# Splitting the constant loads of a two-branch decoder layer into an early and a late group on two DMA queues

## Chip, cores and metric

The kernel runs on the 8 cores of one Trainium2 chip. Each core handles one prompt sequence and an eighth of the sample tokens, with no exchange between cores. The metric is the device time of one execution in microseconds (us), that of the slowest core. TensorE (PE), VectorE (DVE), ScalarE (ACT), GpSimd (POOL) and SyncE (SP) each run their own instruction list in order and meet through semaphores; SP and ACT also issue the DMAs, each on a queue of its own.

## What is computed

One decoder layer with two head groups that read one normalised input through one projection:

```python
h = _rms_norm(x, norm_g)
proj = jnp.einsum('bld,de->ble', h, w_in)
q, f, i, z_a, u, v, z_b = jnp.split(proj, splits, axis=-1)
forget = lbr + (1.0 - lbr) * jax.nn.sigmoid(f)        # lbr from lb_logits
o_a, s_new = _hgrn2_chunked(silu(q), log(forget), 1 - forget, i, s0)
o_a = _rms_norm(o_a, hgrn_norm_g) * silu(z_a)
v_n = _layer_norm(gelu(v), sgu_ln_g, sgu_ln_b)
o_b = gelu(u) * _chunk_spatial_mix(v_n, w_s, b_s) * silu(z_b)
out = x + jnp.einsum('ble,ed->bld', concatenate([o_a, o_b]), w_out)
y = _rms_norm(out, final_norm_g)
```

The outputs are y for the prompt (8 x 2048 x 1024) and for the sample (128 x 8 x 1024), the new recurrent states, and the normalised v rows of the last chunk.

## The kernel before

**Tiles and rounds.** A core's prompt is 16 tiles of 128 tokens (two make one macro tile, 256 tokens); its sample share is one tile of 128 tokens, number 16. Rounds go over the macro tiles in the order 0, sample, 1, 2 up to 7. In each round three generators are interleaved step by step: `gen_proj` (the seven projections of this macro tile), the head work `gen_Hf` and `gen_Hb` of the macro tile before, and `gen_xn`, which loads, normalises and transposes the x tiles of the next one. In the first round there is no head work, and `gen_xn` handles the sample tile: its load `xin<-xs` is the generator's first step and ACT's square of it (L500) the second.

**Order on an engine.** `S.op` and `S.dma` append to an engine's list in the order in which the program calls them, with the waits that follow from the buffers named in `reads` and `writes`. An engine or queue waits in order: what stands behind a waiting instruction waits too.

**Weights.** `load_w` (L433 to L445) loads a 128 x 512 float32 piece of a weight on SP into one of 15 staging slots and converts it to bf16, every odd one on ACT (L445) and every even one on DVE (L439; L443 and L437 for `w_out`). `w_in` is 56 pieces (7 groups of 8, first F, then Q), `w_out` 16. Slots 0 and 1 are halves of `xres[0]`, slots 2 and 3 halves of `xres[1]`, with one buffer record each: slot 1's load waits until slot 0 has landed and been converted, slot 3's for slot 2. The conversions scale by `ngc` (`norm_g`), the first load on SP. All 56 pieces of `w_in` are issued and converted, in program order, ahead of the first round's projections; `ensure_w` does nothing the second time.

**The start.** ACT issues the x tiles 0 and 1, then two groups of constants. `ld_consts` (15 loads, semaphore `const`, record `Bconst`) brings the identities `idb` and `idf`, masks, the scan resets `resetP` and `resetS`, the norm rows, and w_s into `res[0]`; `ld_cols` (8 loads, `const2`, `Bcols`) brings `lbl` (the lower-bound logits), `ghn`, `gln`, `Z8` (written in `C_S`) and `bsrowS` (in `res[1]`). Both groups have `Bres[1]` among their writes, so the second waits for the first to land. After the conversions come six small operations on `lncol` (five on DVE, one on ACT) that make the lower-bound columns of `lbl`; the first readers of them are `kk` (L583) and the logarithm (L586) in the first round.

**The readers.** `idb` is read by PE's transposes of x (L513), `resetP` by the scan (L594). `setup_wprep`, behind the first round, reads w_s, `idf`, `maskPf`, `R8`, `BDf`, `Z8` and the bias rows and prepares the spatial matrices; the head work of later rounds reads the masks, `mcol`, `ghn`, `gln` and the norm rows.

Of the kernel before, what the change touches and what calls it, by code (L numbers as in the profile page):

```python
# [200 lines left out]
def build_nc():  # L201
# [39 lines left out]
    with ExitStack() as es:  # L241
# [288 lines left out]
        def gen_proj(m, first=False):  # L530
# [62 lines left out]
            if prompt:  # L593
                S.op("dve", lambda e: e.tensor_tensor_scan(bb[:].rearrange("p h t -> p (h t)"), resetP[:], Tt[:].rearrange("p h t -> p (h t)"),  # L594
                                                          0.0, ALU.mult, ALU.add), reads=BT + [Bconst], writes=Bbb)
                bb4 = bb[:].rearrange("p h (j t) -> p h j t", j=2)
                S.op("dve", lambda e: e.tensor_copy(rcol[:], bb4[:, :, :, 63]), reads=Bbb, writes=[Brcol])
            else:
                for h in range(4):
                    S.op("dve", lambda e, h=h: e.tensor_tensor_scan(bbv[:, h, :], resetS[:], Tv[:, h, :], 0.0, ALU.mult, ALU.add),  # L600
                         reads=BT + [Bconst], writes=Bbb)

# [42 lines left out]
            for j, n in enumerate(tiles):  # L645
# [57 lines left out]
        def gen_Hf(n):  # L703
# [20 lines left out]
            def mm_s(e):  # L724
                last = None
                for h in range(4):
# [6 lines left out]
            S.op("dve", lambda e: e.copy_predicated(sTm[sti][:], (maskS if sample else maskP)[:], banks[3][:]),  # L733
                 reads=[BK[3], Bconst], writes=[BsTm[sti]])
            pb = banks[5][:, 256:512].bitcast(BF16)
# [37 lines left out]
            else:  # L773
# [13 lines left out]
                for q in range(16):  # L787
                    sbi, cbi, ubank = q % 3, q % 2, (5 if q % 2 == 0 else 3)
                    if q + 1 < 16:
                        ld_s0(q + 1)  # L790
                    S.op("act", lambda e, sbi=sbi, cbi=cbi: e.activation(s0b[cbi][:], s0buf[sbi][:], AF.Copy), reads=[Bs0buf[sbi]], writes=[Bs0b[cbi]])
                    S.op("dve", lambda e, q=q, cbi=cbi: e.tensor_scalar(KhTm[cbi][:], KhT[tb][:], mcol[:, q:q + 1], None, ALU.mult),
                         reads=[BKhT[tb], Bconst], writes=[BKhTm[cbi]])

# [27 lines left out]
                def tr_o(e):  # L822
# [3 lines left out]
                    return last  # L826
                S.op("pe", tr_o, reads=[BoT, Bconst], writes=[BK[ob]])
                yield
# [20 lines left out]
            for h in range(4):  # L849
                S.op("dve", lambda e, h=h: e.scalar_tensor_tensor(t1[tb][:, hs(h)], banks[3][:, hs(h)], gln[:, h:h + 1], Cc[:, hs(h)], ALU.mult, ALU.add),  # L850
                     reads=[BK[3], Bcols, BW], writes=[Bt1[tb]])
            S.op("pool", lambda e: e.tensor_tensor(Pm[tb][:].rearrange("p (h t) -> p h t", h=4), guv[:, :, sl], szbv[:, :, sl], ALU.mult),
# [5 lines left out]
        def gen_Hb(n):  # L858
# [17 lines left out]
            for h in range(4):  # L876
                S.op("dve", lambda e, h=h: e.scalar_tensor_tensor(mixT[tb][:, h, :], pb5[:, hs(h)], ghn[:, h:h + 1], szav[:, h, sl], ALU.mult, ALU.mult),  # L877
                     reads=[BK[7], Bcols] + (Bsza[mb] if sample else [Bsza[mb][h // 2]]), writes=[BmixA[tb]])
            yield
# [17 lines left out]
            S.op("act", lambda e: e.activation(res[tb][:], res[tb][:], AF.Copy, scale=rsf[tb][:]), reads=[Bres[tb], Brsf[tb]], writes=[Bres[tb]])  # L897
            S.op("pool", lambda e: e.tensor_tensor(res[tb][:], res[tb][:], gf_bc[:], ALU.mult), reads=[Bres[tb], Bconst], writes=[Bres[tb]])  # L898
# [33 lines left out]
        for g in g_x0:  # L932
            next(g)
        def ld_consts(e, sem):
# [12 lines left out]
            d(g_bc[:], ln_g.partition_broadcast(128))  # L947
            d(b_bc[:], ln_b.partition_broadcast(128))
            d(bsrow, b_s.rearrange("h t -> (h t)").unsqueeze(0))
            d(maskPf_sc, c_maskPf)  # L950
            d(res[0][:, 0:512].rearrange("p (h s) -> p h s", h=4), w_s.rearrange("h t s -> t h s"))
        NCONST = 15
        S.dma("act", sem_c, ld_consts, writes=[Bconst, Bres[0], Bres[1], BS, BKhT[0]], n=NCONST)

        def ld_cols(e, sem):
            def d(o, i):
                e.dma_start(out=o, in_=i, allow_slow_non_contiguous=True).then_inc(sem, 16)
            d(lbl[:], lb_logits.rearrange("r (h k) -> k r h", k=128))
            d(ghn[:], hgrn_g.rearrange("(h v) -> v h", v=128))
            d(gln[:], ln_g.rearrange("(h e) -> e h", e=128))  # L960
            for h in range(4):
                d(Z8[:, h, :].rearrange("t (j s) -> t j s", j=16), w_s[h, 0:8, 0:8].unsqueeze(1).broadcast_to([8, 16, 8]))
            d(bsrowS.rearrange("o (h j t) -> o h j t", h=4, j=16), b_s[:, 0:8].unsqueeze(1).broadcast_to([4, 16, 8]).unsqueeze(0))
        S.dma("act", sem_c2, ld_cols, writes=[Bcols, Bres[1], BW], n=8)

        ensure_w(W_ORDER[0])
        ensure_w(W_ORDER[1])
        for g in g_x0:
            run(g)
        for g in W_ORDER[2:]:  # L970
            ensure_w(g)
        S.op("dve", lambda e: e.tensor_tensor(lncol[:, :, 0], lbl[:, 0, :], lbl[:, 1, :], ALU.subtract), reads=[Bcols], writes=[Bcols])
        S.op("act", lambda e: e.activation(lncol[:, :, 1], lncol[:, :, 0], AF.Tanh, scale=0.5), reads=[Bcols], writes=[Bcols])
        S.op("dve", lambda e: e.tensor_scalar(lncol[:, :, 3], lncol[:, :, 1], -0.25, 0.25, ALU.mult, ALU.add), reads=[Bcols], writes=[Bcols])
        S.op("dve", lambda e: e.tensor_scalar(lncol[:, :, 2], lncol[:, :, 1], 0.25, -0.25, ALU.mult, ALU.add), reads=[Bcols], writes=[Bcols])
        S.op("dve", lambda e: e.tensor_scalar(lncol[:, :, 0], lncol[:, :, 1], -0.25, 0.25, ALU.mult, ALU.add), reads=[Bcols], writes=[Bcols])
        S.op("dve", lambda e: e.tensor_scalar(lncol[:, :, 1], lncol[:, :, 1], 0.25, 0.75, ALU.mult, ALU.add), reads=[Bcols], writes=[Bcols])

        def setup_wprep():
# [6 lines left out]
            def w_tr(e):  # L986
# [3 lines left out]
                return last  # L990
            S.op("pe", w_tr, reads=[Bconst, Bres[0]], writes=[BK[3]])
            for h in range(4):
# [4 lines left out]
            def w_tile(e):  # L997
# [3 lines left out]
                return last  # L1001
            S.op("pe", w_tile, reads=[Bcols, Bconst, BW], writes=[BK[4]])
            for h in range(4):
                S.op("dve", lambda e, h=h: e.tensor_tensor(WbdT32[:, 128 * h:128 * h + 128], banks[4][:, 128 * h:128 * h + 128], BDf[:], ALU.mult),
                     reads=[BK[4], Bconst], writes=[Bres[1]])
            S.op("dve", lambda e: e.tensor_copy(WbdTb[:], WbdT32), reads=[Bres[1]], writes=[BW])

            def c_mm(e, Wsrc, brow, bank):
# [5 lines left out]
                return last  # L1014
            S.op("pe", lambda e: c_mm(e, WcT32, bsrow, banks[5]), reads=[Bres[0], Bconst, BS, Bmh], writes=[BK[5]])
            S.op("act", lambda e: e.activation(C_P[:], banks[5][:], AF.Copy), reads=[BK[5]], writes=[BW])
            S.op("pe", lambda e: c_mm(e, WbdT32, bsrowS, banks[6]), reads=[Bres[1], Bconst, Bmh], writes=[BK[6]])
            S.op("act", lambda e: e.activation(C_S[:], banks[6][:], AF.Copy), reads=[BK[6]], writes=[BW])
# [108 lines left out]
```

## Time and profile before

| | |
|---|---|
| median of 2 runs | 697.17 us (696.93 to 697.41) |
| the profiled execution | 693.61 us |
| span of its slowest core | 692.1 us (all cores 680.1 to 692.1) |
| PE / DVE / ACT / POOL busy | 57% / 42% / 39% / 29% of the span |
| chain that ended last | PE 23%, DVE 19%, issue 15%, ACT 13%, DMA 13%, POOL 10%, queues of SP, ACT, DVE and POOL 8% |
| DMA | 57.40 MB, mean 83 GB/s |

The profile is of one execution on its slowest core; times count from the start of that core's span. A timeline row gives the start, the length, the engine (a q behind it: its instruction queue, which issues a DMA), the line, the operation, what is written and read, and in brackets how long the engine had been idle and what ended it. No engine is busy for more than 57% of the span, so the time is decided by waits, and those differ from stage to stage.

### The profile page before, as it was taken

To read this page: it belongs to the slowest core of one execution; us is meant where nothing else is said; L and a number is where in the kernel's file an instruction comes from. 1 tells how busy PE (TensorE), PEld (TensorE's weight loads), DVE (VectorE), ACT (ScalarE), POOL (GpSimd) and SP (SyncE) were. 2 spreads that over 40 slices of the span, in tenths; PEclk is the share of its full clock that TensorE was granted. 3 is DMA by queue.
4 is the path that set the end of the run, shared out by engine and by line. 5 is a ranking of instruction groups with operands and counts; after the bars stand their busy time and mean duration, and the time that the engine had idled before them with its cause. 6 is when DMAs were issued, how large, how long until landed. Compare 5 with 4: busy or idle time off the path is not lost.

```text
span 692.1 us, 9236 instructions; the slowest of 8 cores (680.1 to 692.1 us)
## 1 busy us (share of the span) xinstructions
PE 396.6 (57%) x2832; PEld 261.5 (38%) x2832; DVE 293.7 (42%) x637; ACT 273.3 (39%) x510; POOL 201.9 (29%) x191
## 2 busy tenths in 40 slices
PE   0004008319648653449759759849858867964543
PEld 0003007117525532228427426626625634731221
DVE  0022213221466434546356365464465465545441
ACT  0142227311724452226616716624733742641321
POOL 1020001400343060012542542543363263063243
PEclk9998559855878975669979969978988988996777
DMA  6455670070002423542012012112011111001211
GB/s 172 99 179 197 227 234 25 15 274 1 2 30 81 119 62 97 147 126 89 32 61 92 32 63 91 31 62 92 31 61 52 56 42 37 31 30 47 90 47 62
DMA packets 41494, 57.40 MB, mean 83 GB/s; under 512 B 6877, under 2 KB 24933, under 8 KB 41446
## 3 DMA queue, kind: packets, MB, share of 16 engines
q1 hardware_dynamic: 36176, 53.75, 23.7%
q10 hardware_dynamic: 5270, 3.06, 1.9%
q8 instruction: 24, 0.39, 0.2%
q14 instruction: 24, 0.20, 0.1%
HBM read 42.91 MB, written 13.89 MB: 82 GB/s over the span
## 4 chain that ended last, share of the span: by engine, by line
PE 23%; DVE 19%; issue 15%; ACT 13%; DMA 13%; POOL 10%; SPq 4%; ACTq 2%; DVEq 1%; POOLq 1%
PE bank L888 9%; PE bank L555 7%; DMA ss_o<-s0buf 4%; DMA xres<-w_in 3%; SPq L433 3%; DVE mixT L877 3%; POOL Qt L631 2%; POOL Kt L636 2%; POOL Kh L637 2%; DVE vrs L665 2%; DVE kk L583 2%; ACT Tt L586 2%; POOL rso L490 2%; ACT mixT L894 2%; DVE bb L594 2%
## 5 line engine op out<-in xcount | busy, mean ns | idle before, releaser
L555 PE MATMUL bank<-hT,w_in_sb 128*128 128x256 bf16 (+1 forms) x1440 | 167.8, 278 | 44.9 <-ACT Tt L579 42.5
L555 PEld LDWEIGHTS bank<-hT,w_in_sb 128*128 128x128 bf16 x1440 | 139.9, 103 | 66.4 <-issue 46.0
L888 PE MATMUL bank<-w_out_sb,mixT 128*128 128x512 bf16 x272 | 86.7, 484 | 46.7 <-DVE t L850 39.2
L888 PEld LDWEIGHTS bank<-w_out_sb,mixT 128*128 128x128 bf16 x272 | 31.7, 119 | 93.0 <-issue 79.9
L894 ACT ACTIVATE mixT<-res 128x1024 bf16<-128x1024 f32 x17 | 17.9, 1054 | 106.2 <-DVE res L891 104.1
L891 DVE TENSOR_TENSOR res<-bank,xres 128x512 f32<-128x512 f32 x34 | 23.5, 692 | 68.8 <-PE bank L888 68.4
L501 POOL TENSOR_SCALAR rsx<-ssx 128x1 f32<-128x1 f32 x17 | 3.3, 193 | 163.9 <-ACT xn L500 163.4
L513 PE MATMUL bank<-idb,xn 128*128 128x128 bf16 x136 | 12.0, 239 | 62.2 <-POOL xn L503 50.3
L898 POOL TENSOR_TENSOR res<-res,gf_bc 128x1024 f32<-128x1024 f32 x17 | 39.9, 2350 | 14.4 <-ACT res L897 14.4
L668 ACT ACTIVATE vhat<-gv,vrs 128x512 bf16<-128x512 f32 x17 | 13.8, 812 | 71.6 <-DVE vrs L665 55.7
L653 PE MATMUL bank<-w_in_sb,hT 128*128 128x512 bf16 x136 | 36.7, 418 | 8.3 <-ACT gu L642 8.3
L689 PE MATMUL bank<-w_in_sb,hT 128*128 128x512 bf16 x136 | 41.1, 467 | 0.0
L810 DVE SCALAR_TENSOR_TENSOR s0buf<-s0buf,dcolS,bank 128x128 f32<-128x128 f32 x64 | 22.2, 347 | 42.1 <-PE bank L806 33.2
L766 DVE SCALAR_TENSOR_TENSOR Sst<-Sst,dcol,bank 128x128 f32<-128x128 f32 x64 | 22.2, 347 | 29.5 <-PE bank L762 24.5
L513 PEld LDWEIGHTS bank<-idb,xn 128*128 128x128 bf16 x136 | 9.6, 107 | 65.6 <-issue 65.2
L631 POOL TENSOR_TENSOR Qt<-qs,E 128x1024 bf16<-128x1024 bf16 (+1 forms) x9 | 18.3, 2028 | 48.9 <-ACT E L621 48.9
L490 POOL TENSOR_TENSOR rso<-rso,mhalf 128x4 f32<-128x4 f32 x17 | 17.4, 1024 | 49.9 <-DVE rso L489 49.9
L490 POOL TENSOR_TENSOR rsf<-rsf,mhalf 128x1 f32<-128x1 f32 x17 | 9.2, 544 | 74.9 <-DVE rsf L489 74.9
L854 POOL TENSOR_TENSOR mixT<-t,Pm 128x512 bf16<-128x512 bf16 x17 | 19.6, 1151 | 37.4 <-DVE t L850 37.0
L754 PE MATMUL bank<-Spb,Qt 128*128 128x128 bf16 x64 | 11.6, 259 | 27.9 <-DVE Spb L747 27.8
L662 POOL TENSOR_TENSOR vrs<-vrs,mhalf 128x1 f32<-128x1 f32 x17 | 9.2, 544 | 60.3 <-DVE vrs L661 60.3
L877 DVE SCALAR_TENSOR_TENSOR mixT<-bank,ghn,sza 128x128 bf16<-128x128 bf16 x68 | 23.8, 349 | 6.0 <-DVE mixT L877 0.5
(146 smaller groups left out, 740.6 us busy)
## 6 DMA issues: line engine op xcount, KB each, us to landing
xres<-xp SPq DMA_DIRECT2D x16, 512.0 KB, 3.4
yp<-res SPq DMA_DIRECT2D x16, 512.0 KB, 2.9
xin<-xp SPq DMA_DIRECT2D x14, 512.0 KB, 4.3
xres<-w_in SPq DMA_DIRECT2D x16, 256.0 KB, 3.6
s0buf<-s SPq DMA_DIRECT2D x16, 256.0 KB, 3.2
ss_o<-s0buf SPq DMA_DIRECT2D x16, 256.0 KB, 3.1
s0buf<-w_in SPq DMA_DIRECT2D x12, 256.0 KB, 5.0
mixT<-w_in SPq DMA_DIRECT2D x6, 256.0 KB, 7.0
```

Of the source, the lines that this page charges most:

```text
L490: S.op("pool", lambda e: e.tensor_tensor(dst, dst, mhalf[:, 0:width], ALU.pow), reads=[Bdst, Bmh], writes=[Bdst])
L555: last = e.matmul(banks[bk][:, bl * NT:(bl + 1) * NT], w_in_sb[:, c, col0:col0 + 128], hTm[:, c, 0:NT], start=(c == 0), stop=(c == 7))
L631: S.op("pool", lambda e: e.tensor_tensor(f2(Qv), f2(qsv), f2(E1v), ALU.mult), reads=Bqs + BE1, writes=[BQt[mb]])
L653: last = e.matmul(banks[bk][:], hTm[:, c, 128 * j:128 * j + 128], w_in_sb[:, c, 512 * G_V:512 * G_V + 512], start=(c == 0), stop=(c == 7))
L689: last = e.matmul(banks[bk][:], hTm[:, c, 128 * j:128 * j + 128], w_in_sb[:, c, 512 * G_I:512 * G_I + 512], start=(c == 0), stop=(c == 7))
L766: S.op("dve", lambda e, h=h: e.scalar_tensor_tensor(Sst[:, hs(h)], Sst[:, hs(h)], dcol[mb][:, h, j:j + 1], banks[5][:, hs(h)], ALU.mult, A ...
L810: S.op("dve", lambda e, h=h, q=q, sbi=sbi, ubank=ubank: e.scalar_tensor_tensor(s0buf[sbi][:, hs(h)], s0buf[sbi][:, hs(h)], dcolS[:, h, q:q ...
L877: S.op("dve", lambda e, h=h: e.scalar_tensor_tensor(mixT[tb][:, h, :], pb5[:, hs(h)], ghn[:, h:h + 1], szav[:, h, sl], ALU.mult, ALU.mult) ...
L888: last = e.matmul(banks[bko][:], mixT[tb][:, c, :], w_out_sb[:, c, 512 * hf:512 * hf + 512], start=(c == 0), stop=(c == 7))
L891: S.op("dve", lambda e, hf=hf, bko=bko: e.tensor_tensor(res[tb][:, 512 * hf:512 * hf + 512], banks[bko][:], xres[tb][:, 512 * hf:512 * hf ...
L894: S.op("act", lambda e: e.activation(mixT[tb][:].rearrange("p c t -> p (c t)"), res[tb][:], AF.Square, accum_out=ssf[tb][:]), reads=[Bres[ ...
L898: S.op("pool", lambda e: e.tensor_tensor(res[tb][:], res[tb][:], gf_bc[:], ALU.mult), reads=[Bres[tb], Bconst], writes=[Bres[tb]])
```

## The change

The constants are split in three. `idb`, `resetP` and `lbl` form a new group `ld_urgent`, which ACT issues behind the x tiles on the semaphore `const3`; `Bconst` and `Bcols` now stand for these three alone. The other 13 of `ld_consts` and the other 7 of `ld_cols` are issued by SP, after all 56 loads of `w_in`, under the new records `Bc2` and `Bc3`, which are added to the reads of every later reader. The six `lncol` operations move to the place between the conversions of the groups F and Q, with the two x tiles' normalisation, and those of the other five groups.

```diff
+        Bc2, Bc3 = Buf("const_late"), Buf("cols_late")
+        sem_c3 = S.dmasem("const3")
+
+        def ld_urgent(e, sem):
+            e.dma_start(out=idb[:], in_=c_idb).then_inc(sem, 16)
+            e.dma_start(out=resetP[:], in_=c_resetP).then_inc(sem, 16)
+            e.dma_start(out=lbl[:], in_=lb_logits.rearrange("r (h k) -> k r h", k=128), allow_slow_non_contiguous=True).then_inc(sem, 16)
+        S.dma("act", sem_c3, ld_urgent, writes=[Bconst, Bcols], n=3)
+        ensure_w(W_ORDER[0])
+        ensure_w(W_ORDER[1])
+        for g in g_x0:
+            run(g)
+        S.op("dve", lambda e: e.tensor_tensor(lncol[:, :, 0], lbl[:, 0, :], lbl[:, 1, :], ALU.subtract), reads=[Bcols], writes=[Bcols])
...
+        for g in W_ORDER[2:]:
+            ensure_w(g)
         def ld_consts(e, sem):
             def d(o, i):
                 e.dma_start(out=o, in_=i).then_inc(sem, 16)
-            d(idb[:], c_idb)
             d(idf[:], c_idf)
...
-            d(resetP[:], c_resetP)
...
-        NCONST = 15
-        S.dma("act", sem_c, ld_consts, writes=[Bconst, Bres[0], Bres[1], BS, BKhT[0]], n=NCONST)
+        NCONST = 13
+        S.dma("sp", sem_c, ld_consts, writes=[Bc2, Bres[0], Bres[1], BS, BKhT[0]], n=NCONST)
...
-            d(lbl[:], lb_logits.rearrange("r (h k) -> k r h", k=128))
...
-        S.dma("act", sem_c2, ld_cols, writes=[Bcols, Bres[1], BW], n=8)
-
-        ensure_w(W_ORDER[0])
-        ensure_w(W_ORDER[1])
-        for g in g_x0:
-            run(g)
-        for g in W_ORDER[2:]:
-            ensure_w(g)
...
+        S.dma("sp", sem_c2, ld_cols, writes=[Bc3, Bres[1], BW], n=7)
```

On ACT, at the start of the program, these rows stood ahead of and at the first conversion before (the last load of the first group, the second group, L445; `xres` is a staging slot, `dma_const` the landing of the first group):

```order
L936 DMA res<-w_s 128x4x128
L957 DMA lbl<-lb_logits 128x8x1 [waits dma_const]
L957 DMA ghn<-hgrn_g 128x4x1
L957 DMA gln<-ln_g 128x4x1
L957 DMA C_S<-w_s 8x16x8 x4
L957 DMA res<-b_s 1x64x8
L445 ACTIVATE w_in_sb<-xres,ngc 128x512 [waits dma_wstg0,dma_const0]
```

And these are all that stand ahead of it, and at it, now:

```order
L498 DMA xin<-xp 128x1024 x2
L938 DMA idb<-c_idb 128x128
L939 DMA resetP<-c_resetP 128x1024
L940 DMA lbl<-lb_logits 128x8x1
L445 ACTIVATE w_in_sb<-xres,ngc 128x512 [waits dma_wstg0,dma_const0]
L445 ACTIVATE w_in_sb<-xres,ngc 128x512 [waits dma_wstg2]
```

Twenty DMAs and the wait `dma_const` have gone from ACT's queue.

On SP the difference lies between the last loads of `w_in` and the load of the sample tile, `xin<-xs` (the last rows of the 13 and all of the second group):

```order
 L433 DMA sza<-w_in 128x512 [waits dma_wstg10,eng_act]
+L957 DMA idf<-c_idf 128x128
...
+L957 DMA res<-w_s 128x4x128
+L976 DMA ghn<-hgrn_g 128x4x1 [waits dma_const]
+L976 DMA gln<-ln_g 128x4x1
+L976 DMA C_S<-w_s 8x16x8 x4
+L976 DMA res<-b_s 1x64x8
 L498 DMA xin<-xs 128x1024 [waits dma_xin0,eng_pool]
 L433 DMA gu<-w_out 128x512 [waits dma_wstg11]
```

Twenty DMAs and one wait (`dma_const`) have moved in front of the sample tile's load and of the first loads of `w_out`.

On ACT, around the same tile (L579 are F's two tanh evictions, L500 the square of the sample tile, behind which the logarithms L586 follow):

```order
 L445 ACTIVATE w_in_sb<-Qt,ngc 128x512 [waits dma_wstg7]
 L445 ACTIVATE w_in_sb<-Kh,ngc 128x512 [waits dma_wstg9]
-L973 ACTIVATE lncol<-lncol 128x4 [waits eng_dve]
 L579 ACTIVATE Tt<-bank 128x512 [waits eng_pe] x2
 L500 ACTIVATE xn,ssx<-xin 128x1024 [waits dma_xin0,eng_act,eng_pool]
```

The `lncol` row has moved forward; the square stands where it stood, between the tanh evictions and the logarithms.

## Rows read from the trace of the kernel before

**Rows 1.** The spans of the cores, slowest core:

```profile
core 2: 692.1 us, clock 0.806
```

**Rows 2.** Timeline of the first 26 us, ACT and its queue (start, length):

```profile
2.01 0.45 ACTq L936 DMA_DIRECT2D idb<-c_idb  x1
...
11.47 2.60 ACTq L936 DMA_DIRECT2D res<-w_s  x1
19.29 0.39 ACTq L957 DMA_DIRECT2D lbl<-lb_logits  x1
...
22.48 0.76 ACTq L957 DMA_DIRECT2D res<-b_s  x1
23.38 1.28 ACT L445 ACT_TABLE_LOAD   x1 [23.38 <-issue]
24.68 0.72 ACT L445 ACTIVATE w_in_sb<-xres,ngc 128x512 bf16<-128x512 f32 x1
```

**Rows 3.** Line 433 on SP from 1.4 to 2 us, core 2:

```profile
L433 SPq DMA_DIRECT2D xres<-w_in x1: 591/591/591, 1.6 to 1.6; - x1
...
DMA to landing us min/median/max: 10.0/10.0/10.0
```

**Rows 4.** Windows (us; engines' busy time, then PEclk, DMA share, GB/s):

```profile
8.00:18.00 10.00, 0.00 (x0) 0.00 (x0) 0.00 (x0) 0.00 (x0) 0.00 (x0) 1.00 0.90 228
18.00:26.00 8.00, 0.00 (x0) 0.00 (x0) 0.00 (x0) 2.00 (x2) 0.00 (x0) 1.00 0.22 16
64.00:66.00 2.00, 0.00 (x0) 0.00 (x0) 0.96 (x2) 0.74 (x2) 0.00 (x0) 0.92 1.02 383
100.00:102.00 2.00, 0.00 (x0) 0.00 (x0) 0.60 (x2) 1.09 (x2) 0.00 (x0) 0.50 1.04 413
106.00:108.00 2.00, 2.00 (x17) 1.68 (x16) 0.00 (x0) 1.99 (x5) 1.35 (x2) 0.84 0.01 4
```

**Rows 5.** Timeline at the end of the weight stream:

```profile
95.56 0.45 SPq L433 DMA_DIRECT2D sza<-w_in  x1
96.15 0.55 SPq L498 DMA_DIRECT2D xin<-xs  x1
...
102.31 0.48 DVE L439 TENSOR_SCALAR w_in_sb<-sza,ngc 128x512 bf16<-128x512 f32 x1 [0.86 <-DMA sza<-w_in]
102.72 0.16 DVE L972 TENSOR_TENSOR lncol<-lbl 128x4 f32<-128x4 f32 x1
...
103.08 1.07 ACT L579 ACTIVATE Tt<-bank 128x512 f32<-128x512 f32 x2
...
104.04 1.06 ACT L500 ACTIVATE xn<-xin 128x1024 bf16<-128x1024 f32 x1
...
104.40 1.38 DVE L583 TENSOR_SCALAR kk<-Tt,lncol 128x256 bf16<-128x256 f32 x4
```

**Rows 6.** The same load as in Rows 3, core 1:

```profile
DMA to landing us min/median/max: 7.3/7.3/7.3
```

**Rows 7.** Timeline, a table load of ACT that follows a wait:

```profile
173.80 1.28 ACT L586 ACT_TABLE_LOAD   x1 [0.69 <-DVE kk L583]
```

**Rows 8.** DMA issues: what, queue, count, KB each, median us to landing:

```profile
xin<-xp SPq DMA_DIRECT2D x14, 512.0 KB, 4.3
...
gf_bc<-fin_g ACTq DMA_DIRECT2D x1, 512.0 KB
xin<-xs SPq DMA_DIRECT2D x1, 512.0 KB, 7.4
```

**Rows 9.** Line 783 (state loads, same shape as w_s), issue ns min/median/max:

```profile
L783 SPq DMA_DIRECT2D s0buf<-s x16: 367/368/537, 221.9 to 298.2; - x16
```

**Rows 10.** Timeline, PE alone:

```profile
53.41 8.04 PE L555 MATMUL bank<-hT,w_in_sb 128*128 128x256 bf16 x48 [1.05 <-DVE hT L517]
...
103.92 4.97 PE L555 MATMUL bank<-hT,w_in_sb 128*128 128x256 bf16 x32 [42.46 <-ACT Tt L579]
...
111.22 8.89 PE L555 MATMUL bank<-hT,w_in_sb 128*128 128x256 bf16 x80
```

**Rows 11.** Timeline, ACT's first conversion of `w_out`:

```profile
132.95 0.61 ACT L443 ACTIVATE w_out_sb<-gu 128x512 bf16<-128x512 f32 x1
```

More of the change, by code:

```diff
@@ L600, in gen_proj @@
                     S.op("dve", lambda e, h=h: e.tensor_tensor_scan(bbv[:, h, :], resetS[:], Tv[:, h, :], 0.0, ALU.mult, ALU.add),
-                         reads=BT + [Bconst], writes=Bbb)
+                         reads=BT + [Bconst, Bc2, Bc3], writes=Bbb)
             def ev_za(bp, src, Bsrc):
@@ L733, in gen_Hf @@
             S.op("dve", lambda e: e.copy_predicated(sTm[sti][:], (maskS if sample else maskP)[:], banks[3][:]),
-                 reads=[BK[3], Bconst], writes=[BsTm[sti]])
+                 reads=[BK[3], Bconst, Bc2, Bc3], writes=[BsTm[sti]])
             pb = banks[5][:, 256:512].bitcast(BF16)
@@ L792, in gen_Hf @@
                     S.op("dve", lambda e, q=q, cbi=cbi: e.tensor_scalar(KhTm[cbi][:], KhT[tb][:], mcol[:, q:q + 1], None, ALU.mult),
-                         reads=[BKhT[tb], Bconst], writes=[BKhTm[cbi]])
+                         reads=[BKhT[tb], Bconst, Bc2, Bc3], writes=[BKhTm[cbi]])
                     def mm_q(e, q=q, cbi=cbi):
@@ L826, in tr_o @@
                     return last
-                S.op("pe", tr_o, reads=[BoT, Bconst], writes=[BK[ob]])
+                S.op("pe", tr_o, reads=[BoT, Bconst, Bc2, Bc3], writes=[BK[ob]])
                 yield
@@ L850, in gen_Hf @@
                 S.op("dve", lambda e, h=h: e.scalar_tensor_tensor(t1[tb][:, hs(h)], banks[3][:, hs(h)], gln[:, h:h + 1], Cc[:, hs(h)], ALU.mult, ALU.add),
-                     reads=[BK[3], Bcols, BW], writes=[Bt1[tb]])
+                     reads=[BK[3], Bcols, Bc2, Bc3, BW], writes=[Bt1[tb]])
             S.op("pool", lambda e: e.tensor_tensor(Pm[tb][:].rearrange("p (h t) -> p h t", h=4), guv[:, :, sl], szbv[:, :, sl], ALU.mult),
@@ L877, in gen_Hb @@
                 S.op("dve", lambda e, h=h: e.scalar_tensor_tensor(mixT[tb][:, h, :], pb5[:, hs(h)], ghn[:, h:h + 1], szav[:, h, sl], ALU.mult, ALU.mult),
-                     reads=[BK[7], Bcols] + (Bsza[mb] if sample else [Bsza[mb][h // 2]]), writes=[BmixA[tb]])
+                     reads=[BK[7], Bcols, Bc2, Bc3] + (Bsza[mb] if sample else [Bsza[mb][h // 2]]), writes=[BmixA[tb]])
             yield
@@ L897, in gen_Hb @@
             S.op("act", lambda e: e.activation(res[tb][:], res[tb][:], AF.Copy, scale=rsf[tb][:]), reads=[Bres[tb], Brsf[tb]], writes=[Bres[tb]])
-            S.op("pool", lambda e: e.tensor_tensor(res[tb][:], res[tb][:], gf_bc[:], ALU.mult), reads=[Bres[tb], Bconst], writes=[Bres[tb]])
+            S.op("pool", lambda e: e.tensor_tensor(res[tb][:], res[tb][:], gf_bc[:], ALU.mult), reads=[Bres[tb], Bconst, Bc2, Bc3], writes=[Bres[tb]])
             pend_st.append(lambda: out_events.append(S.dma(STQ, sem_y[tb], lambda e, sem: e.dma_start(out=dsty, in_=res[tb][:]).then_inc(sem, 16), reads=[Bres[tb]])))
@@ L933, in build_nc @@
             next(g)
+        Bc2, Bc3 = Buf("const_late"), Buf("cols_late")
[10 more added lines that the diff above has]
+        S.op("dve", lambda e: e.tensor_tensor(lncol[:, :, 0], lbl[:, 0, :], lbl[:, 1, :], ALU.subtract), reads=[Bcols], writes=[Bcols])
+        S.op("act", lambda e: e.activation(lncol[:, :, 1], lncol[:, :, 0], AF.Tanh, scale=0.5), reads=[Bcols], writes=[Bcols])
+        S.op("dve", lambda e: e.tensor_scalar(lncol[:, :, 3], lncol[:, :, 1], -0.25, 0.25, ALU.mult, ALU.add), reads=[Bcols], writes=[Bcols])
+        S.op("dve", lambda e: e.tensor_scalar(lncol[:, :, 2], lncol[:, :, 1], 0.25, -0.25, ALU.mult, ALU.add), reads=[Bcols], writes=[Bcols])
+        S.op("dve", lambda e: e.tensor_scalar(lncol[:, :, 0], lncol[:, :, 1], -0.25, 0.25, ALU.mult, ALU.add), reads=[Bcols], writes=[Bcols])
+        S.op("dve", lambda e: e.tensor_scalar(lncol[:, :, 1], lncol[:, :, 1], 0.25, 0.75, ALU.mult, ALU.add), reads=[Bcols], writes=[Bcols])
+        for g in W_ORDER[2:]:
+            ensure_w(g)
         def ld_consts(e, sem):
@@ L990, in w_tr @@
                 return last
-            S.op("pe", w_tr, reads=[Bconst, Bres[0]], writes=[BK[3]])
+            S.op("pe", w_tr, reads=[Bconst, Bc2, Bc3, Bres[0]], writes=[BK[3]])
             for h in range(4):
@@ L1001, in w_tile @@
                 return last
-            S.op("pe", w_tile, reads=[Bcols, Bconst, BW], writes=[BK[4]])
+            S.op("pe", w_tile, reads=[Bcols, Bconst, Bc2, Bc3, BW], writes=[BK[4]])
             for h in range(4):
                 S.op("dve", lambda e, h=h: e.tensor_tensor(WbdT32[:, 128 * h:128 * h + 128], banks[4][:, 128 * h:128 * h + 128], BDf[:], ALU.mult),
-                     reads=[BK[4], Bconst], writes=[Bres[1]])
+                     reads=[BK[4], Bconst, Bc2, Bc3], writes=[Bres[1]])
             S.op("dve", lambda e: e.tensor_copy(WbdTb[:], WbdT32), reads=[Bres[1]], writes=[BW])
@@ L1014, in c_mm @@
                 return last
-            S.op("pe", lambda e: c_mm(e, WcT32, bsrow, banks[5]), reads=[Bres[0], Bconst, BS, Bmh], writes=[BK[5]])
+            S.op("pe", lambda e: c_mm(e, WcT32, bsrow, banks[5]), reads=[Bres[0], Bconst, Bc2, Bc3, BS, Bmh], writes=[BK[5]])
             S.op("act", lambda e: e.activation(C_P[:], banks[5][:], AF.Copy), reads=[BK[5]], writes=[BW])
-            S.op("pe", lambda e: c_mm(e, WbdT32, bsrowS, banks[6]), reads=[Bres[1], Bconst, Bmh], writes=[BK[6]])
+            S.op("pe", lambda e: c_mm(e, WbdT32, bsrowS, banks[6]), reads=[Bres[1], Bconst, Bc2, Bc3, Bmh], writes=[BK[6]])
             S.op("act", lambda e: e.activation(C_S[:], banks[6][:], AF.Copy), reads=[BK[6]], writes=[BW])
```

10 lines of the change are left out of this document (2 added, 8 removed).

## Prediction

> **What bounds the kernel now.** I read four views in this order: the spans of the cores, the timeline of the first 26 us, the timeline around 100 us, and the windows of DMA rate and TensorE clock. The slowest core is core 2 with 692.1 us [rows 1]; its execution took 693.61 us, and the median of the two runs shown is 697.17 us. My sum is made against 693.61 and then carried to 697.17, which is 3.56 higher, by adding the same difference.
>
> The reader is to see two places. The first is the start. ACT issues 15 constant loads and is done with the issuing of the last one at 11.47 + 2.60 = 14.07 us; then it stands still until 19.29, because the second group writes part of `res[1]` as the first group does and so waits for the whole first group to land. It issues eight more loads, and only at 23.38 does it load its function table and at 24.68 convert the first piece of weight [rows 2]. That piece, loaded on SP from 1.56 us, had landed 10.0 us after its issue, at 11.6 [rows 3]. So ACT's queue, not the memory, sets the start: from 18 to 26 us the DMA engines are busy 0.22 of the time and move 16 GB/s [rows 4]. All later weight loads hang on this first conversion, because slot 1 shares a buffer with slot 0 and SP waits in order.
>
> The second place is the end of the weight stream. At 95.56 SP issues the last `w_in` load, at 96.15 the sample tile (`xin<-xs`), at 102.31 DVE converts the last piece, at 103.08 ACT takes F's two tanh evictions and at 104.04 the square of the sample tile [rows 5]. That square stands in ACT's order ahead of everything else of the first round: four logarithms, q, za, zb, u, v. Nothing of the first round goes on without it, and the sample tile's load stands on SP behind whatever is put there. What is left of the program follows the first round in a chain without outside appointments, so a shift of this square passes to the end one to one.
>
> **Step 1, ACT's start.** ACT now issues the two x tiles and three loads, some 3.5 us of work, and then waits for slot 0. How soon slot 0 lands with the other loads gone from the start no row shows. Core 2's 10.0 us stands at one end and core 1's 7.3 at the other [rows 3, 6]; I take the middle, 8.65, so it lands at 1.56 + 8.65 = 10.2. Where a table load and a wait meet, the table load comes after the wait: ACT sat idle on a DVE result first and loaded the table then [rows 7]. So the 1.28 us of the table is not hidden, and 23.38 becomes 10.2: 13.2 us earlier (ends 23.38 - 11.56 = 11.8 and 23.38 - 8.9 = 14.5).
>
> Here a rule of the Trainium skill speaks against the change. Its page "DMA: Bandwidth & Descriptors", section "Issuing engines are not separate DMA queues", says that DMAs of all issuing engines run on the same 16 DMA engines and interleave, and that spreading them over queues saves only the sequencer's time, usually small beside the transfer. Whether it was the shared engines or the queue that held the start is what decides: the row shows ACT's queue held for over 20 us, 5 of them waiting [rows 2], with the engines nearly idle at the end of it [rows 4], which is more than the rule's word "small" allows. By the rule alone step 1 would be worth nothing; by the rows it is worth 13.2 us.
>
> **Step 2, the lower-bound columns.** The six small `lncol` operations now stand between the two parts of the weight conversions. On DVE they took from 102.72 to the next operation at 104.40, 1.68 us [rows 5]. Before slot 2's conversion they hold SP, which waits on that conversion for slot 3: the stream loses 1.7 us (end: nothing). What they gave back at their old place is nothing, since the square, not the tanh, goes last there. The stream is thus 13.2 - 1.7 = 11.5 us earlier (ends 10.1 and 14.5).
>
> **Step 3, SP's new work.** SP is free for the constants at 96.15 - 11.5 = 84.65. Twenty loads now stand ahead of the sample tile, and the second group still waits for the first: same shared `res[1]`. Three parts:
> The thirteen of the first group. Weight pieces are still in flight; before, from 96.15 to the last conversion at 102.31 is 6.2 us [rows 5]. By their shapes the 13 loads are 1,646 KB, 1.69 MB (the largest is `gf_bc`, 512 KB [rows 8]). The mean rate while constants flowed, 8 to 18 us, was 228 GB/s [rows 4], which gives 7.4 us. Together 13.6. Low end: 413 GB/s, the best rate of the weight stream [rows 4], 4.1 us, together 10.3. High end: what the first group took before, from its first issue at 2.01 to the release at 19.29, 17.3 us [rows 2]. The issuing itself is no longer than that: 13 at 0.37 us [rows 9] are 4.8, and ACT's whole group needed 12.1, from 2.01 to 14.07.
> The seven of the second group: from 19.68, when `lbl` had been issued, to 22.48 + 0.76 = 23.24, 3.5 us [rows 2] (low: 7 at 0.37 [rows 9], 2.6).
> The sample tile's landing: 4.3 us, the median of the same 512 KB load on SP; it took 7.4 with weights in flight [rows 8], the high end.
> Sum: 13.6 + 3.5 + 4.3 = 21.4 us, ends 17.2 and 28.2. The tile lands at 84.65 + 21.4 = 106.05, and the square starts at 106.1, where it started at 104.04: 2.1 us later. The ends are 96.15 - 14.5 + 17.2 = 98.85, 5.2 earlier, and 96.15 - 10.1 + 28.2 = 114.25, 10.2 later. The gain of the start is paid back almost whole: ACT will finish the last conversions about 11 us earlier and then wait some 14 us for the sample tile.
>
> **Step 4, TensorE behind that wait.** PE runs 32 matmuls after the tanh, then has the sample tile's transposes in its order and stands still. Before, it went on after a short pause. PE's first burst ended at 61.45 [rows 10]; it then idled, and the granted clock was 0.92 on the mean of 64 to 66 and 0.50 from 100 to 102 [rows 4], that is, it fell from 2.4 to 1.2 GHz. Now PE idles for some 14 us between the burst and the transposes, so I count on the same fall. A burst of 32 that began at 1.2 GHz took 4.97 us, with the clock rising in 106 to 108; 80 that followed took 8.89, that is 3.56 for 32 [rows 4, 10]. The difference, 1.4 us, is paid once more, and here it is on the path, because ACT takes each za and zb eviction as PE delivers it. Ends: nothing, if the clock holds; or the 48 matmuls of the last za and the zb evictions at the rate of 32 in 4.97, which is 7.5 against 5.3, so 2.2.
>
> **What costs nothing, and under what cover.** The identity, `resetP` and `lbl` are issued by 3.5 us, and even the first of their readers comes behind 14 weight pieces. The late constants land near 98 us; their first reader on PE stands behind the first round's matmuls, of which the 80 from 111.22 alone end at 120.1 [rows 10], over 20 us of cover; without it PE would wait in order. The first five `w_out` loads now follow the sample tile near 103 us; ACT converts the first at 132.95 [rows 11]; if they were later than that, the prompt's first round would wait for them. The added waits are on events long past by then.
>
> **Sum.** 693.61 + 2.1 + 1.4 = 697.1 us against the profiled execution; carried to the median, 697.17 + 3.5 = 700.7 us. Bounds: -5.2 + 0 and 10.2 + 2.2 on 697.17, so 692.0 to 709.6.
>
> **Rivals.** A measurement of this kernel can tell about 2% from no change, 13.9 us.
> First, the constants flow fast and the gain survives in part. For it speaks that a load of w_s's shape is issued in 0.37 us on SP [rows 9], against 2.60 on ACT [rows 2]. With all low ends the time is 692.0. To be faster by 2% the tile would have to land at 104.04 - 13.9 = 90.1, 5.5 us after the first constant is issued, and twenty issues at 0.37 us take 7.4 already.
> Second, the constants are slower than before: small rows behind the last weights in one queue, and the wait of the second group in between. With the high ends the time is 709.6. With step 4 as it is it passes 2% where the square is 12.5 us later instead of 2.1, that is, where the sum of step 3 reaches 21.4 + 10.4 = 31.8 us.
> Third, slower by one mechanism: the weight stream is no earlier, because the transfers and not ACT's queue set it, while SP's 21.4 us are paid in full. The tile lands at 96.15 + 21.4 = 117.55, 13.5 later, with step 4 14.9, so 712.1 us, slower by 2.1%. It decides if the stream gains less than 1 us. The DMA engines' 16 GB/s from 18 to 26 us [rows 4] speaks against it. The section of the Trainium skill named in step 1 would have it so.
>
> **How the numbers follow.** My forecast, the repayment to within a few microseconds (694 to 706), 0.72; first rival below 694, 0.12, of it 0.02 under 683.2; second, above 706, 0.12, of it 0.03 over 711.1; third, 0.04, all but 0.01 of it over 711.1. The range 692 to 709 leaves out most of the third and part of the first two, under 0.2. So faster 0.02, same 0.92, slower 0.06.
>
> **What would show it.** Right: ACT's first conversion near 11.5 us; F's tanh near 91; then an idle ACT until the sample tile's load, issued near 102, releases the square near 106; PE's transposes after it at clock 0.5; all of the rest as before. Step 1 is wrong if the first conversion comes after 14 us; step 3 if SP's wait for the first constant group ends much before 95 or after 102; step 4 if the clock is 1.0 at the transposes. The whole is wrong if the square does not wait for the sample tile.

## Result and the profile after

| | before | after |
|---|---|---|
| median | 696.92 us (693.07 to 699.54, 13 runs) | 702.07 us (699.23 to 707.97, 14 runs) |
| ratio, with its 95% interval | | 1.0083 (1.0059 to 1.0107) |
| span of the slowest core in the profile | 692.1 us (core 2) | 699.3 us (core 1) |
| busy PE / DVE / ACT / POOL | 57 / 42 / 39 / 29% | 57 / 42 / 39 / 29% |

The change makes the kernel 0.8% slower: inside the forecast range (692 to 709 us) and 1.4 us above the forecast of 700.7. It is real, since the interval excludes 1, but below the 2% that were called a change. Medians and ratios, here and below, leave out the few executions in which one die ran at a lower granted clock and clearly longer.

First the start on ACT's queue, where [rows 2] stood before (timeline of the slowest core, start and length in us):

```profile
3.96 0.55 ACTq L940 DMA_DIRECT2D lbl<-lb_logits  x1
10.62 1.28 ACT L445 ACT_TABLE_LOAD   x1 [10.62 <-DMA xres<-w_in]
11.92 0.72 ACT L445 ACTIVATE w_in_sb<-xres,ngc 128x512 bf16<-128x512 f32 x1
```

ACT now waits for the first piece of weight and for nothing else; the table load comes after that wait, and the first conversion is at 11.92 instead of 24.68. Then the end of the weight stream, where [rows 5] stood (the same core; SP's queue, ACT and PE):

```profile
88.27 0.57 SPq L433 DMA_DIRECT2D sza<-w_in  x1
88.90 0.64 SPq L957 DMA_DIRECT2D idf<-c_idf  x1
...
95.62 0.45 SPq L957 DMA_DIRECT2D res<-w_s  x1
...
96.68 1.07 ACT L579 ACTIVATE Tt<-bank 128x512 f32<-128x512 f32 x2
...
97.51 5.38 PE L555 MATMUL bank<-hT,w_in_sb 128*128 128x256 bf16 x32 [47.90 <-ACT Tt L579]
102.18 0.38 SPq L976 DMA_DIRECT2D ghn<-hgrn_g  x1
...
106.10 0.37 SPq L498 DMA_DIRECT2D xin<-xs  x1
...
111.68 1.06 ACT L500 ACTIVATE xn<-xin 128x1024 bf16<-128x1024 f32 x1 [13.94 <-DMA xin<-xs]
...
118.27 1.01 PE L513 MATMUL bank<-idb,xn 128*128 128x128 bf16 x8 [15.38 <-ACT qs L590]
...
119.08 10.11 PE L555 MATMUL bank<-hT,w_in_sb 128*128 128x256 bf16 x80
```

SP is done with the weights at 88.90 and then needs 17.2 us until it may issue the sample tile: 7.2 us of issuing, 6.1 us of standing still for the landing of the first group (96.07 to 102.18), 3.9 us for the second group. ACT has F's tanh evictions behind it by 97.7 and stands idle for 13.94 us until that tile has landed. What the start won is waited away here.

Which core is slowest differs between the two executions (before, the cores' spans lay between 680.1 and 692.1), so sizes below are means over the timelines of the eight cores, each of one execution:

| mean of 8 cores, us | before | after | with the sample tile first |
|---|---|---|---|
| ACT's first conversion | 24.4 | 11.1 | 11.1 |
| SP done with `w_in` | 94.9 | 86.6 | 85.7 |
| from there to the sample tile's issue | 0 | 17.5 | 0 |
| its issue to the square on ACT | 7.2 | 4.3 | 7.4 |
| square on ACT | 102.1 | 108.4 | 93.1 |
| square to the first exponential's table load | 13.3 | 15.2 | 13.3 |
| first `w_out` conversion | 131.0 | 139.2 | 122.0 |

### The profile page after: what moved, and what is told of

Read it like the earlier page. It is cut to its first block, busy times and chain, and to the rows that moved or that the text cites. A ratio compares the mean times of both kernels' runs of the same rounds, so it can differ in the third digit from the quotient of the medians.

```text
span 699.3 us, 9241 instructions; the slowest of 8 cores (687.6 to 699.3 us)
## 1 busy us (share of the span) xinstructions
PE 395.5 (57%) x2832; PEld 261.5 (37%) x2832; DVE 292.8 (42%) x637; ACT 273.5 (39%) x510; POOL 201.2 (29%) x191
## 4 chain that ended last, share of the span: by engine, by line
PE 22%; DVE 19%; ACT 14%; issue 14%; DMA 12%; POOL 10%; SPq 5%; DVEq 1%; POOLq 1%; ACTq 0%
PE bank L888 9%; PE bank L555 6%; DMA xres<-w_in 5%; SPq L433 4%; DVE mixT L877 3%; DVE vrs L665 2%; POOL Qt L631 2%; POOL Kt L636 2%; DMA ss_o<-s0buf 2%; POOL Kh L637 2%; POOL rso L490 2%; ACT Tt L586 2%; ACT mixT L894 2%; DVE bb L594 2%; DVE kk L583 2%
## 5 line engine op out<-in xcount | busy, mean ns | idle before, releaser
L888 PE MATMUL bank<-w_out_sb,mixT 128*128 128x512 bf16 x272 | 86.2, 482 | 46.7 <-DVE t L850 39.3
L668 ACT ACTIVATE vhat<-gv,vrs 128x512 bf16<-128x512 f32 x17 | 13.8, 813 | 70.6 <-DVE vrs L665 55.5
L653 PE MATMUL bank<-w_in_sb,hT 128*128 128x512 bf16 x136 | 36.9, 420 | 7.9 <-ACT gu L642 7.9
L689 PE MATMUL bank<-w_in_sb,hT 128*128 128x512 bf16 x136 | 39.2, 451 | 0.0
L513 PEld LDWEIGHTS bank<-idb,xn 128*128 128x128 bf16 x136 | 10.3, 112 | 68.9 <-issue 68.5
L594 DVE TENSOR_TENSOR_SCAN bb<-resetP,Tt 128x1024 f32<-128x1024 bf16 x8 | 18.3, 2290 | 33.0 <-ACT Tt L586 33.0
```

Of the source, the lines that this page charges most:

```text
L513: last = e.transpose(pbank[:, 128 * c:128 * c + 128], xn[xb][:, 128 * c:128 * c + 128], idb[:])
L653: last = e.matmul(banks[bk][:], hTm[:, c, 128 * j:128 * j + 128], w_in_sb[:, c, 512 * G_V:512 * G_V + 512], start=(c == 0), stop=(c == 7))
L689: last = e.matmul(banks[bk][:], hTm[:, c, 128 * j:128 * j + 128], w_in_sb[:, c, 512 * G_I:512 * G_I + 512], start=(c == 0), stop=(c == 7))
L888: last = e.matmul(banks[bko][:], mixT[tb][:, c, :], w_out_sb[:, c, 512 * hf:512 * hf + 512], start=(c == 0), stop=(c == 7))
```

## Experiments

The theory: the start does gain, and the gain is lost because twenty loads stand on SP in front of the sample tile, on which ACT waits in order. Rivals: the constants cost wherever they stand, by transfers that they share; or the start's gain is eaten by the weight stream itself. Each ratio is against runs of the kernel before on the same chip, with its 95% interval.

| kernel | median us | ratio |
|---|---|---|
| sample tile first | 686.39 | 0.9871 (0.9844 to 0.9898) |
| no wait between the late groups | 698.88 | 1.0046 (1.0017 to 1.0075) |
| `lncol` back | 699.23 | 1.0058 (1.0034 to 1.0082) |
| PE kept at work in the wait | 699.84 | 1.0072 (1.0040 to 1.0104) |
| before, without the group wait | 691.60 | 0.9946 (0.9917 to 0.9974) |
| sample tile first and `lncol` back | 683.00 | 0.9815 (0.9790 to 0.9840) |
| second late group behind the sample tile | 695.20 | 0.9992 (0.9967 to 1.0018) |

**The sample tile first.** One edit on the changed kernel; one empty step keeps the square at its place in ACT's order.

```diff
+        g_xs = gen_xn(NTILE_P)
+        next(g_xs)
+
         def ld_consts(e, sem):
...
-            gX = chain(*[gen_xn(n) for n in nxt_tiles]) if nxt_tiles else None
+            gX = (delayed(g_xs, 1) if r == 0 else chain(*[gen_xn(n) for n in nxt_tiles])) if nxt_tiles else None
```

Expected: 

> The changed kernel with one thing moved: SP issues the sample tile's load (xin<-xs) behind the last w_in load and ahead of the twenty late constants, ACT's order unchanged. Theory (the loss is the place of twenty loads ahead of the sample tile on SP): the idle of ACT ahead of the sample tile's square, 13 to 16 us in the changed kernel, falls below 1 us, the square comes near 94.5 us on the mean of the cores (108.4 in the changed kernel, 102.1 before), and the whole takes 687 to 692 us, faster than before by about 1%. Rival (the constants cost wherever they stand, by the transfers they share with the weights or by the w_out loads that are now behind them): another wait takes its place and the time is 697 us or more.

Measured 686.39 us, 0.6 below the expected range. The timelines of its slowest core, SP's queue and ACT:

```profile
89.79 0.40 SPq L498 DMA_DIRECT2D xin<-xs  x1
90.24 0.61 SPq L960 DMA_DIRECT2D idf<-c_idf  x1
...
104.51 0.38 SPq L979 DMA_DIRECT2D ghn<-hgrn_g  x1
...
107.92 0.39 SPq L433 DMA_DIRECT2D gu<-w_out  x1
```

```profile
97.09 1.06 ACT L579 ACTIVATE Tt<-bank 128x512 f32<-128x512 f32 x2
98.78 1.06 ACT L500 ACTIVATE xn<-xin 128x1024 bf16<-128x1024 f32 x1 [0.62 <-DMA xin<-xs]
...
127.68 0.61 ACT L443 ACTIVATE w_out_sb<-gu 128x512 bf16<-128x512 f32 x1
```

The same loads take as long as before, 14.3 us here from the first to the end of the group wait (13.8 in the changed kernel, mean of the cores), but now nobody waits for them: the idle before the square is 0.62 us, the square comes at 93.1 on the mean of the cores, and the first piece of `w_out`, issued at 107.92, is only wanted at 127.68. Against the kernel before, the place on the queue turns 0.8% slower into 1.3% faster. The rival that the constants cost wherever they stand falls.

**No wait between the late groups.** The first group claims `res[1]`, which it does not write; without the claim SP issues the second group at once.

```diff
-        S.dma("sp", sem_c, ld_consts, writes=[Bc2, Bres[0], Bres[1], BS, BKhT[0]], n=NCONST)
+        S.dma("sp", sem_c, ld_consts, writes=[Bc2, Bres[0], BS, BKhT[0]], n=NCONST)
```

Expected: 

> The changed kernel without res[1] among the writes of the first late group (it writes only res[0]), so that SP issues the second group without waiting for the first to land. Theory (most of the price is that SP stands still until the constants have landed): the sample tile's load is issued 6 to 7 us earlier and the square comes 5 to 6 us earlier, 696 to 697 us. Rival (the price is the transfers, which stand in one queue ahead of the tile): the tile lands at most 2 us earlier, 700 to 702 us.

Measured 698.88 us, between the two. SP's queue on its slowest core, and below it the same four loads of `C_S` in the changed kernel (its core 1):

```profile
84.19 0.42 SPq L957 DMA_DIRECT2D idf<-c_idf  x1
...
89.86 2.24 SPq L957 DMA_DIRECT2D res<-w_s  x1
92.15 0.89 SPq L976 DMA_DIRECT2D ghn<-hgrn_g  x1
...
94.00 5.90 SPq L976 DMA_DIRECT2D C_S<-w_s  x4
...
100.85 0.37 SPq L498 DMA_DIRECT2D xin<-xs  x1
```

```profile
103.15 2.00 SPq L976 DMA_DIRECT2D C_S<-w_s  x4
```

The semaphore wait is gone, but now SP is held at the issuing: the four small loads of `C_S` take 5.90 us here (4.5 on the mean of the cores) and 2.00 in the changed kernel (mean 1.8), where the first group had landed before them. From the first late constant to the square the mean of the cores is 18.9 us, against 21.8 in the changed kernel: of the 6.5 us won at the wait (13.8 down to 7.3), 3.4 come back as issuing.

**The second late group behind the sample tile**, the first still ahead of it. The sample tile's load is issued between `ld_consts` and `ld_cols`, by the edit shown first.

Expected: 

> The changed kernel with only the seven loads of the second late group (and their wait) put behind the sample tile's load; the thirteen of the first group still stand ahead of it. Theory (SP's standing still and the small-element issues are 8 to 10 us of the price, the transfers in front of the tile the rest): the tile is issued about 7 us after the first late constant, the square comes 15 to 17 us after it (21.8 in the changed kernel, 18.9 without the wait between the groups), and the whole takes 695 to 698 us. Rival (the landing of the thirteen alone sets it): square 19 us or more after the first constant, 699 us or more.

Measured 695.20 us. SP's queue on its slowest core:

```profile
89.09 0.73 SPq L957 DMA_DIRECT2D idf<-c_idf  x1
...
97.81 1.37 SPq L498 DMA_DIRECT2D xin<-xs  x1
105.82 0.38 SPq L979 DMA_DIRECT2D ghn<-hgrn_g  x1
```

The tile is issued 7.6 us after the first constant (mean of the cores), and the square comes 16.2 us after that constant, as the theory had it; the tile's own way to the square is longer here, 8.7 us, than in the changed kernel (4.3), where the constants had landed before it. With the other runs that sorts the price: of the 21.8 us, 5.6 are the second group and its wait; 16.2 remain with the first group alone; and 7.4 are left, from the tile's own issue, when no constant stands ahead.

**`lncol` back** behind the conversions, as before the change.

```diff
-        S.op("dve", lambda e: e.tensor_tensor(lncol[:, :, 0], lbl[:, 0, :], lbl[:, 1, :], ALU.subtract), reads=[Bcols], writes=[Bcols])
...
         for g in W_ORDER[2:]:
             ensure_w(g)
...
+        S.op("dve", lambda e: e.tensor_tensor(lncol[:, :, 0], lbl[:, 0, :], lbl[:, 1, :], ALU.subtract), reads=[Bcols], writes=[Bcols])
```

Expected: 

> The changed kernel with the six lncol operations back at their old place behind all conversions. Theory: the weight stream ends 1.5 to 1.7 us earlier and the whole takes 700 to 701 us. Rival (the stream's pace is set by the transfers of the cores that share memory): it ends as late as in the changed kernel, 702 us.

Measured 699.23 us, below the expected range and 2.8 below the changed kernel's median; the intervals of the two ratios overlap. The weight stream ended 2.4 us earlier (84.1 on the mean of the cores, against 86.6), but that alone decides nothing: in the profiled execution of the kernel without the wait between the late groups, whose program is that of the changed kernel up to there, it ended at 83.5. The place itself shows in the timelines. Behind the copy of the second x tile's transposes (L517) DVE comes to slot 2's conversion (L439), on which SP waits for its next load; in the changed kernel the `lncol` operations stand between. Core 1 with `lncol` back:

```profile
41.00 0.69 DVE L517 COPY hT<-bank 128x1024 bf16<-128x1024 bf16 x1 [4.05 <-PE bank L513]
41.60 0.48 DVE L439 TENSOR_SCALAR w_in_sb<-xres,ngc 128x512 bf16<-128x512 f32 x1
...
42.21 0.33 SPq L433 DMA_DIRECT2D xres<-w_in  x1
```

and core 1 of the changed kernel:

```profile
41.17 0.69 DVE L517 COPY hT<-bank 128x1024 bf16<-128x1024 bf16 x1 [4.05 <-PE bank L513]
41.77 0.15 DVE L946 TENSOR_TENSOR lncol<-lbl 128x4 f32<-128x4 f32 x1
...
43.28 0.49 DVE L439 TENSOR_SCALAR w_in_sb<-xres,ngc 128x512 bf16<-128x512 f32 x1
...
43.90 0.33 SPq L433 DMA_DIRECT2D xres<-w_in  x1
```

From the copy to SP's next load it is 1.21 us against 2.73, and on the mean of the cores the difference is the same: the price of the place is 1.5 us.

**With both edits**, `lncol` back and the sample tile first:

Expected: 

> The two single edits together: the sample tile's load ahead of the twenty late constants, and the six lncol operations back behind the conversions. Theory (the two prices add): the weight stream ends 1.5 to 2.5 us earlier than with the sample tile's load first alone, of which the lncol operations at their old place give back 0.5 to 0.7; the whole takes 684 to 686 us. Rival (the pace of the stream is set by the cores' common memory, so the lncol place has no price): 686 to 688 us.

Measured 683.00 us, ratio 0.9815, 1 us below the expected range: 3.4 us below the sample tile first alone, by medians of five executions each from different chips; the intervals only just do not overlap (0.9840 and 0.9844). The stream ended 2.1 us earlier than with the sample tile first alone. That the place of `lncol` has a price is shown by the rows above; that it is as much as 3.4 us is not. This is the fastest kernel of the study, 1.9% faster than the one before.

**PE kept at work in the wait.** 136 matmuls on data already there, into a bank that nobody reads, between the 32 matmuls after the tanh and the sample tile's transposes.

```diff
+                def warm(e):
+                    last = None
+                    for i in range(136):
+                        last = e.matmul(banks[7][:, 0:256], w_in_sb[:, 0, 512 * G_F:512 * G_F + 128], hTm[:, 0, 0:256],
+                                        start=True, stop=True)
+                    return last
+                S.op("pe", warm, reads=BhTm + Bw_in[G_F], writes=[BK[7]])
```

Expected: 

> The changed kernel with 136 added matmuls of 256 columns (into bank 7, never read) on PE between the 32 matmuls after F's tanh and the sample tile's transposes, so that PE works through ACT's wait for the sample tile. Theory (TensorE's clock has fallen in that wait): from the square to the table load for the first exponential 13.3 us as before instead of 15.2 (mean of cores), the 80 matmuls in about 8.9 us instead of 10.1, granted clock 1.0 there, and the whole 700 to 701 us. Rival (the clock is not on the path there): unchanged at 702 us; if the added matmuls outlast the wait, later than that.

Measured 699.84 us, which cannot be told from the changed kernel. The trace tells more, because the added work ended before the tile was ready on some cores and after it on others. PE on core 1, where the work reached the transposes:

```profile
100.76 15.01 PE L612 MATMUL bank<-hT,w_in_sb 128*128 128x256 bf16 x136
115.61 0.61 PE L513 MATMUL bank<-idb,xn 128*128 128x128 bf16 x8
116.05 8.90 PE L555 MATMUL bank<-hT,w_in_sb 128*128 128x256 bf16 x80
```

and on core 0, where 6.15 us of idling were left:

```profile
114.10 1.01 PE L513 MATMUL bank<-idb,xn 128*128 128x128 bf16 x8 [6.15 <-ACT qs L590]
114.91 10.81 PE L555 MATMUL bank<-hT,w_in_sb 128*128 128x256 bf16 x80
```

On cores 1 to 6, where PE had at most 0.65 us of idling, the 80 matmuls take 8.89 or 8.90 us at a granted clock of 1.0 (read on cores 1 and 6). On cores 3 to 5 the transposes start 6.6 us after the square, as before, and the chain from the square to the table load is 13.3 us, as before. On cores 1, 2 and 6 the added work was still running when the tile was ready: the transposes start 7.3, 7.3 and 8.1 us after the square, and the chain is 13.8, 13.8 and 14.7. The added work on core 6, and the transposes behind it:

```profile
102.86 15.01 PE L612 MATMUL bank<-hT,w_in_sb 128*128 128x256 bf16 x136
117.71 0.61 PE L513 MATMUL bank<-idb,xn 128*128 128x128 bf16 x8
```

On cores 0 and 7, with idling of 6.15 and 4.48 us, the matmuls take 10.81 and 10.41 and the chain 15.4 and 14.8. So the slower matmuls after that idle time do cost the 1.9 us: where PE came to the transposes in time and at full clock, the chain is that of the kernel before. Whether the whole gets shorter without them the run does not show, since its slowest core, 7, is one of those that kept the gap, and on three others the added work itself was in the way.

**The kernel before without the group wait.** The same claim on `res[1]` taken out of the first group on ACT's queue; nothing else.

Expected: 

> The kernel before with one wait taken away: the first constant group no longer claims res[1] (it writes only res[0]), so ACT issues the second group at once. Nothing is moved. Theory (a shift of the start passes to the end one to one when nothing is put in front of the sample tile): the first conversion comes 4 to 5 us earlier than 24.4 (mean of the cores), the square as much, and the whole takes 692 to 693 us against 696 to 697 before. Rival (the stream's later pace eats what the start gives): the first conversion comes earlier and the time stays at 696 us or more.

Measured 691.60 us, just below the expected range. The first conversion came only 2.4 us earlier (22.0, mean of the cores), not 4 to 5. ACT on the slowest core, and below it the load of `ghn` in the kernel before (core 2):

```profile
14.70 0.78 ACTq L957 DMA_DIRECT2D lbl<-lb_logits  x1
15.51 2.21 ACTq L957 DMA_DIRECT2D ghn<-hgrn_g  x1
...
22.08 1.28 ACT L445 ACT_TABLE_LOAD   x1 [22.08 <-issue]
```

```profile
19.71 0.61 ACTq L957 DMA_DIRECT2D ghn<-hgrn_g  x1
```

Again the issuing takes longer behind loads that have not landed (2.21 us for `ghn`, 0.61 before). The square came 2.8 us earlier, the mean span of the profiled executions 1.6 and the median 4.7 (the interval of the ratio is 1.8 to 5.8 us): an earlier start does reach the end when nothing is put in front of the sample tile, and the rival that the stream eats it falls for this shift.

## Why the prediction was right, point by point

**Step 1** held. ACT's first conversion was forecast near 11.5 us and came at 11.1 (mean of the cores), 13.4 us earlier; 13.2 was the estimate. The third rival, that the shared transfers and not ACT's queue set the start, is refuted by that row. The section of the Trainium skill from which it came (page "DMA: Bandwidth & Descriptors", "Issuing engines are not separate DMA queues") has the queue's time as usually small; here it was not, and the measurement decides. That the transfers interleave on the same engines, which it says too, no run here shows or refutes.

**Step 2** was the term that failed in size. The stream was to be 11.5 us earlier and was 8.4 (94.9 to 86.6). The `lncol` price was right, 1.5 for 1.7. The rest went in two places that I had taken as unchanged: 1.2 us between ACT's first conversion and the second transpose copy (28.1 us before, 29.3 after), and 2.3 us in the later rounds (40.7 us before, 43.0 after, from the load of slot 4 behind that copy to the end of the stream); 13.4 - 1.2 - 1.5 - 2.3 is 8.4. These two losses do not follow from the program alone. The kernel without the wait between the late groups has the same program up to the end of the stream, and in its profiled execution the two stretches took 28.3 and 40.9 us: there the stream was 11.4 us earlier than before, as forecast. That execution was the shortest of its kernel (692.38 us, median 698.88), so it is not the usual case; the size of this term varies from execution to execution, and the last section shows what the 2.3 us go with.

**Step 3** held term by term: 13.8 us to the end of the group wait (13.6), 3.7 for the second group (3.5), 4.3 for the tile's landing (4.3). That the square was 6.3 us later instead of 2.1 comes from step 2 (3.1), from these small differences (0.4), and from core 2, which I took for all: from the tile's issue to the square it needed 7.9 us before, the mean core 7.2 (0.7).

**Step 4** held as a mechanism, with 1.9 us for 1.4. The windows of the changed kernel's slowest core, to be read beside [rows 4] (columns as there):

```profile
104.00:118.00 14.00, 0.00 (x0) 0.00 (x0) 1.68 (x1) 6.26 (x9) 1.85 (x3) 0.64 0.49 133
118.00:120.00 2.00, 1.73 (x13) 1.50 (x14) 1.39 (x4) 1.10 (x3) 0.00 (x0) 0.50 0.00 0
120.00:122.00 2.00, 2.00 (x13) 1.47 (x12) 1.21 (x2) 0.00 (x0) 0.00 (x0) 0.61 0.00 0
122.00:124.00 2.00, 2.00 (x21) 1.78 (x19) 0.00 (x0) 0.60 (x1) 0.00 (x0) 1.00 0.00 0
```

PE is idle throughout the first window, in which the granted clock falls to a mean of 0.64, and begins the transposes at 0.50, that is at 1.2 GHz; the matmuls reach 2.4 GHz only by 122.

**The sum.** By these sizes the first `w_out` conversion was to be 3.5 us later and was 8.2. Of this the spans show 6.5 (their mean goes from 686.7 to 693.1) and the medians 5.2. Behind the first round some 2 us came back: from ACT's write of `C_S`, which follows the first round, to the end the mean core took 519.8 us instead of 522.1. Over the nine traces that stretch takes 519.8 to 523.1 us, so this may be scatter between executions; no run separates the cause, and it stays open. That the forecast came within 1.4 us was thus partly luck: up to the first `w_out` conversion it was 4.7 us short (3.1 in step 2, 0.4 in step 3, 0.7 for the core taken, 0.5 in step 4), and the 2 us hid a part of that. That a shift of the square passes to the end is borne out best by the sample tile first: its square came 9.0 us earlier than in the kernel before, the mean span 9.2.

**The other rivals.** The fast one did not occur: the load of w_s was indeed issued faster on SP (1.0 us on the mean of the cores, 1.6 on ACT before), but the first group needed 13.8 us to land (forecast 13.6, low end 10.3). The slow one, high ends in every term, did not either; only the low end of the stream's gain came to pass, below the end of 10.1 that I had given it.

## What to carry to other kernels

When loads are moved to make room in one queue, look at what stands behind their new place and who waits for that: here the kernel was 0.8% slower than the one before with the loads ahead of one tile's load, and 1.3% faster with the same loads behind it. Put late loads behind the last load that someone waits for soon, and in front of one that has long cover. A claim on a buffer that a group does not write is a wait; removing it gave less than the wait's length here, 3.1 of 6.5 us on SP and 2.4 of 6.2 on ACT, because the loads behind it were then issued more slowly.

## What the runs showed of the hardware

**Behind loads that have not landed, issuing takes longer.** On SP the four loads of `C_S` took 1.8 us to issue (mean of the cores) after the first group had landed, and 4.5 us right behind its thirteen loads; on ACT `ghn` took 0.6 and 2.7 us. Taking the semaphore away moved part of the wait into the issuing, on SP and on ACT alike. What in the queue holds the engine the traces do not show.

**Neighbouring cores that loaded at the same time were slower.** In the nine traces of this case (before, after and the seven experiments; 36 pairs of cores 0 and 1, 2 and 3, and so on), two rounds of staging slots (from SP's load into slot 4 in the second round to that in the fourth) took 37.2 us on the mean where the two cores of a pair came to that load of the third round more than 3 us apart (16 pairs), 39.1 us at 2 to 3 us (5), 39.6 at 1 to 2 (11), and 40.6 below 1 (4). In the five traces whose program is the same up to the end of the weight loads (the changed kernel, sample tile first, no wait between the late groups, second late group behind, PE kept at work; 20 pairs) it is 37.4 (7 pairs), 39.3 (3), 40.0 (6) and 40.6 us (4), so the time goes with the distance where the edit is none. In the changed kernel three of the four pairs were within 2 us, in the kernel before one was. Windows of the changed kernel during such a round, core 1 (its neighbour 0.4 us away) and core 3 (its neighbour 4.4 us away), each with the same 13 conversions:

```profile
66.00:80.00 14.00, 0.00 (x0) 0.00 (x0) 3.35 (x7) 4.33 (x6) 0.00 (x0) 0.50 0.83 231
```

```profile
62.00:74.00 12.00, 0.00 (x0) 0.00 (x0) 3.40 (x7) 4.33 (x6) 0.00 (x0) 0.50 0.79 263
```

Core 1 moved 231 GB/s and took 14 us for what core 3 did in 12 at 263. The Trainium skill, page "HBM Reference", says that the two cores of a pair share the bandwidth of their memory and that each gets less when both stream. The association agrees with it in direction; the share that the page gives, about 358 GB/s for each core, lies above both rates, so it does not by itself yield 231. The association would account for the 2.3 us that step 2 lost: the two cores of a pair were 3.4 us apart on the mean in the kernel before, 1.8 in the changed kernel, and 3.9 in the execution without the wait between the late groups, where that loss was absent. What sets the distance is open. No run moved one core alone, so the cause is argued, not shown.
